# RMS norms of two transformer blocks: the last two chunks of squares join the VectorE sum, and TensorE sums one tile

### What is the reference?

```python
def rmsnorm(x, g):
    xf = x.astype(jnp.float32)
    y = xf * lax.rsqrt(jnp.mean(xf * xf, axis=-1, keepdims=True) + EPS)
    return (y * g.astype(jnp.float32)).astype(x.dtype)
...
def first_block(...):
    ...
        u = rmsnorm(h, g_ffn[l])
        hid = causal_dwconv(u @ w_up[l], ffn_conv_w[l])
        h = h + (jax.nn.silu(hid[..., :D_FF]) * hid[..., D_FF:]) @ w_down[l]
    return rmsnorm(h, g_final)
...
def second_block(...):
    ...
    for l in range(DEPTH_2):
        h = rmsnorm_2(x, norm_mix[l])
        proj = h @ w_in[l]
        ...
        x = x + merged @ w_out[l]
        h = rmsnorm_2(x, norm_ffn[l])
        g, u = jnp.split(h @ w_ffn_in[l], 2, axis=-1)
        x = x + (jax.nn.silu(g) * u) @ w_ffn_out[l]
    return x
```

### What was edited?

VectorE adds the squares of the last two chunks, too, to the tile `sqsum`. TensorE makes one product of the ones with that tile for each sum, in place of three products (one with `sqsum`, two with the squares of chunks 6 and 7). The sum stands behind the fifth chunk of the first bare panel, and no longer behind the third. The first norm's sum keeps its place.

```diff
             def sum_squares():
 
                 sums = 2 if n.final else 1
-                pe.wait_ge(S.n_part, t.up(S.n_part, DC // 2 - 1))
+                pe.wait_ge(S.n_part, t.up(S.n_part, DC // 2))
                 for b in range(sums):
-                    mm(X[b], ones[:], sqsum[:, b, :], start=True, stop=False)
-                t.up(S.n_square, DC // 2 - 1)
-                for i in range(2):
-                    pe.wait_ge(S.n_square, t.up(S.n_square))
-                    for b in range(sums):
-                        ins = mm(X[b], ones[:], tmp[1 + 2 * b][:, i, :], start=False, stop=(i == 1))
+                    ins = mm(X[b], ones[:], sqsum[:, b, :], start=True, stop=True)
                 ins.then_inc(S.n_summed, 1)
...
-            def opening(count, low=vl, sum_at=2, final=False):
+            def opening(count, low=vl, sum_at=4, final=False):
...
-                t.up(S.n_part)
+                t.up(S.n_part, 2)
                 ahead(done=1)
...
-                t.up(S.n_part, DC // 2 - 1)
+                t.up(S.n_part, DC // 2)
                 ahead(3, done=1)
...
             def gather(s, final=False, first=False):
 
-                dve.wait_ge(S.n_square, t.up(S.n_square))
+                dve.wait_ge(S.n_square, t.up(S.n_square, 2 if s == DC // 2 - 1 else 1))
...
-                if s == DC // 2 - 2:
-                    t.up(S.n_square, 2)
...
                     if g:
                         bare_low(s, g)
-                        if s < DC // 2 - 1:
-                            gather(s, final)
+                        gather(s, final)
...
-            for s in range(DC // 2 - 1):
+            for s in range(DC // 2):
                 gather(s, first=True)
```

### What did one profiled run look like?

How to read it: one execution, slowest core, us unless ns; L and a number is a source line. 1 busy time by engine, 2 the same in 40 slices (tenths; PEclk the granted TensorE clock), 3 DMA queues, 4 the chain that set the end, 5 groups by cost and what they waited for, 6 DMA issues and landing times.

```text
span 2626.2 us, 30117 instructions
## 1 busy us (share of the span) xinstructions
PE 2553.7 (97%) x12440; PEld 2088.4 (80%) x12440; DVE 1149.1 (44%) x1977; ACT 991.7 (38%) x1128; POOL 1082.5 (41%) x816
## 2 busy tenths in 40 slices
PE   7999999999999999989999999999999999999998
PEld 5887777878888787877788888888787778888887
DVE  6452353365424366987434111124698743411112
ACT  4523543343323454635434222235463543422220
POOL 4333334544545443213264444444321326444442
PEclk9999999999999999999999999999999999999999
DMA  4222222322333232222132222233222212222222
GB/s 160 80 79 66 82 80 81 96 97 82 98 99 98 90 97 69 73 64 66 49 96 96 97 96 96 97 97 97 69 73 65 65 50 95 97 97 96 96 96 80
DMA packets 209012, 226.81 MB, mean 86 GB/s; under 512 B 4482, under 2 KB 198236, under 8 KB 208748
## 3 DMA queue, kind: packets, MB, share of 16 engines
q1 hardware_dynamic: 208368, 224.74, 27.0%
q10 hardware_dynamic: 507, 0.15, 0.0%
HBM read 217.01 MB, written 2.10 MB: 83 GB/s over the span
## 4 chain that ended last, share of the span: by engine, by line
PE 80%; DVE 14%; ACT 4%; DMA 1%; issue 1%; SPq 0%; POOL 0%; DVEq 0%; ACTq 0%
PE psum L487 71%; PE psum L764 1%; PE psum L776 1%; PE psum L753 1%; DVE top L2059 1%; DVE attT L1744 1%; ACT wh L1029 1%; DVE ul L1935 1%; PE psum L635 1%; DVE score L2061 1%; DVE dec L1730 1%; DVE normed L1686 1%; DVE merged L1958 1%; DVE tmp L1822 1%; DVE tmp L1824 0%
## 5 line engine op out<-in xcount | busy, mean ns | idle before, releaser
L1599 POOL TENSOR_TENSOR wl<-raw,wh 128x512 fp32r<-128x512 f32 x812 | 1082.3, 1367 | 1519.0 <-ACT wh L1029 1387.3
L487 PE MATMUL psum<-uh,wh 128*128 128x512 f32 x2016 | 803.5, 399 | 13.1 <-DVE ul L1935 4.3
L487 PE MATMUL psum<-uh,wl 128*128 128x512 f32 x2016 | 789.5, 392 | 0.0
L487 PE MATMUL psum<-ul,wh 128*128 128x512 f32 x2016 | 789.0, 391 | 0.0
L1029 ACT CAST wh<-raw 128x2048 fp32r<-128x2048 f32 (+1 forms) x206 | 387.0, 1880 | 299.2 <-DMA raw<-in_w_ffn_out 120.0
L487 PEld LDWEIGHTS psum<-uh,wh 128*128 128x128 f32 x2016 | 380.9, 189 | 101.0 <-issue 13.7
L487 PEld LDWEIGHTS psum<-uh,wl 128*128 128x128 f32 x2016 | 380.5, 189 | 80.7
L487 PEld LDWEIGHTS psum<-ul,wh 128*128 128x128 f32 x2016 | 381.2, 189 | 77.9 <-issue 2.4
L487 PE MATMUL psum<-fh,wl 128*128 128x512 f32 x528 | 205.7, 390 | 0.0
L487 PE MATMUL psum<-fl,wh 128*128 128x512 f32 x528 | 205.7, 390 | 0.0
L487 PE MATMUL psum<-fh,wh 128*128 128x512 f32 x528 | 205.7, 390 | 0.0
(11 more groups left out here) (353 smaller groups left out, 3343.1 us busy)
## 6 DMA issues: line engine op xcount, KB each, us to landing
raw<-in_w_in SPq DMA_DIRECT2D x78, 1024.0 KB, 5.3
raw<-in_w_ffn_in SPq DMA_DIRECT2D x44, 1024.0 KB, 5.1
raw<-in_w_up SPq DMA_DIRECT2D x22, 1024.0 KB, 5.1
raw<-in_w_ffn_out SPq DMA_DIRECT2D x16, 1024.0 KB, 5.1
raw<-in_w_down SPq DMA_DIRECT2D x8, 1024.0 KB, 5.1
raw<-in_w_out SPq DMA_DIRECT2D x8, 1024.0 KB, 5.1
raw<-in_w_ffn_out SPq DMA_DIRECT2D x8, 768.0 KB, 4.4
raw<-in_w_o SPq DMA_DIRECT2D x4, 1024.0 KB, 5.2
```

Source lines behind the costliest of these rows:

```text
L487: ins = mm(dst, x, y, start=first and i == 0, stop=last and i == len(todo) - 1)
L1599: ins = nc.gpsimd.tensor_tensor(wl[p % 3][:, w], raw[p % 3][:, w], wh[p % 3][:, w].bitcast(F32), ALU.subtract)
```

### How fast was the old version?

| | |
|---|---|
| time, median of 3 runs | 2625.77 us (2624.51 to 2629.67) |
| span of the profiled execution | 2626.2 us |
| PE (TensorE products) busy | 2553.7 us, 97% |
| DVE (VectorE) busy | 1149.1 us, 44% |
| ACT (ScalarE) busy | 991.7 us, 38% |
| POOL (GpSimd) busy | 1082.5 us, 41% |
| chain that ended last, by engine | PE 80%, DVE 14%, ACT 4%, DMA 1%, issue 1% |

### What was expected?

TensorE was taken to bound the kernel around the norms: 12.0 us of removed products less 2.7 us of deductions left 9.3 us, giving 2616.5 us, between 2612.5 and 2621.0.

### Faster or slower?

New time over old: 1.0029, so close to no change.

| | before | changed |
|---|---|---|
| time, median | 2626.76 us (20 runs, 2621.35 to 2632.62) | 2633.39 us (20 runs, 2629.19 to 2639.18) |
| ratio, 95% interval | | 1.0029 (1.0024 to 1.0035) |
| span of the profiled execution | 2626.2 us | 2627.4 us |

The account below looks back on a forecast made before the run.

Parts of the forecast that it names:

- a wait of 1.7: Doubled norm: with four adds and twice the squares, TensorE may wait some 1.7 us, deducted from the gain.
- less 1 us in the first norm: First norm: adds coincide with GpSimd's work, may take 1.67 us each (the longest row), and may eat 1 us.
- Products removed: TensorE at each sum: two products of 0.86 us go, 1.72 us; seven sums give 12.0 us.
- The chain behind it hardly moves: Last norm: sum ends near 2261.1, root started at 2261.91 with ScalarE busy until then, so hardly any delay.
- Whatever its queue loses should leave the end as well: Around the norms: TensorE runs without idle time, so the 12.0 us of removed products should shorten the kernel.
- The way to the other side that was named: Every norm: 1.67 us adds delay sum and scaled activations, some 2.5 us per sum against 1.72 saved; about 2631 us; slower 0.03.

### Why was the prediction wrong?

The forecast was 9.3 us faster; the kernel became 6.63 us slower.

**The main cause of the loss is the late root of the doubled norm** (the first block's final norm and the second block's first, two sums at once): **the chain from that root on had no slack.** With that norm alone changed the kernel took 2633.83 us (before: 2627.16), the full loss; with that norm alone put back it took 2629.14. The root, second root, scaling and eviction (copying out) of the first bare pair must all be done before a pair of result buffers in PSUM is free for the third bare panel, and already before the change TensorE waited 1.37 us there. In the traces the distance from the root to the third panel's first product is the same in all kernels, so each microsecond by which the root comes late delays that product by as much, whatever TensorE saved in its own queue:

| doubled norm | first bare product to root, us | root to third bare panel, us | median time, us |
|---|---|---|---|
| before | 11.47 | 17.38 | 2626.6 to 2627.2 |
| five single norms changed, this one not | 11.47 | 17.38 | 2629.14 |
| all changed, this sum moved into the second bare panel | 16.18 | 17.38 | 2632.69 |
| all changed | 17.81 | 17.39 | 2633.39 |
| only this norm changed | 18.51 | 17.39 | 2633.83 |
| kernel before, only this sum moved into the second bare panel | 20.67 | 17.39 | 2636.94 |

The last row settles it: with no product and no add altered, a root 9.2 us later made the kernel 10.3 us slower. In the changed kernel the granted clock fell once more behind the wait at the third bare panel, to a mean of 0.52 from 938.40 to 941.70 (1.00 at that place before); that adds some 1.6 us, an estimate from 3.3 us at about half clock.

**The late root is less than the whole miss.** For the doubled norm the forecast had a gain of 1.7 us (two sums at 1.72, less a wait of 1.7), and changing it alone lost 6.67 us: 8.4 us of the miss. For the five single norms it had a gain of 7.6 us (five sums, less 1 us in the first norm), and changing them alone lost 1.98 us (interval: 0.3 gained to 4.5 lost): 9.6 us. The two parts come to 18.0 us where the whole miss is 15.9, which their intervals allow. So two steps failed, and the cause of the second is shown only in part.

**Products removed: right.** The forecast took 0.86 us for a product with the ones and 1.72 us saved for a sum. At the last norm the trace shows 1.71. TensorE's busy time fell by 9.9 us.

**"The chain behind it hardly moves": right for the norm it was read from, wrong for the doubled one.** This is the first step that failed, and with it the term of 1.7 us for TensorE's wait in the doubled norm. In the last norm the root came 8.56 us after the first bare product, before 8.48, because ScalarE was busy until then. In the doubled norm it came after 17.81 us in place of 11.47. The forecast allowed TensorE a wait of 1.7 us there, with no timeline of that norm behind it, and took the chain behind the sum as not delayed. The wait was 7.0 us, for three reasons that a single norm does not have. VectorE was still in the gather of the third pair when the residual's products ended and added the last pair 4.0 us after the first bare product started, before the change too, where the last norm needs 0.27. ScalarE had four squares to make. And two of VectorE's four added adds ran beside GpSimd at 1.63 us. Slow adds could have been seen there before the change: the forecast put its longest row, 1.67 us, in the first norm, but that row (907.14) and the other adds of 1.66 us are from the doubled norm, and in the first norm all adds took 0.69 us. Ahead of the root there had been some room: the sum's products ended near 914.6, while ScalarE loaded a table (rows of the kernel before, VectorE and then ScalarE):

```profile
905.45 1.66 DVE L1637 TENSOR_TENSOR sqsum<-sqsum,tmp 128x512 f32<-128x512 f32 x1
907.14 1.67 DVE L1639 TENSOR_TENSOR sqsum<-sqsum,tmp 128x512 f32<-128x512 f32 x1
...
914.97 1.28 ACT L1129 ACT_TABLE_LOAD   x1
916.27 0.69 ACT L1129 ACTIVATE root<-psum,small 128x512 f32<-128x512 f32 x1
```

These 1.7 us were all that a later sum could use. After the idle stretch TensorE's two products, and what followed, ran at half clock: granted 0.50, the 1.2 GHz level, from 916.59 to 921.07 (windows of the changed kernel; the columns are the busy time of PE, PEld, DVE, ACT and POOL with instruction counts, then the granted clock, DMA share and GB/s):

```profile
904.60:909.40 4.80, 4.80 (x22) 3.76 (x21) 3.35 (x4) 2.04 (x4) 4.42 (x3) 1.00 0.59 198
909.40:916.59 7.19, 0.16 (x2) 0.00 (x1) 6.00 (x7) 4.64 (x5) 3.76 (x3) 0.84 0.00 0
916.59:921.07 4.48, 4.48 (x7) 2.23 (x8) 1.09 (x1) 0.66 (x1) 2.29 (x2) 0.50 0.00 0
```

**"Whatever its queue loses should leave the end as well": the second step that failed, in the single norms too.** The five single norms (five sums, 8.6 us by the forecast) gave no gain: with them alone changed the ratio was 1.0008 (0.9999 to 1.0017), and with the last three alone 1.0010 (1.0001 to 1.0019). Two things are seen. TensorE, now earlier, waits longer for work that did not get as much earlier. In the trace with the five single norms changed it waits 3.4 instead of 2.1 us in the feed-forward norm of the first block, in front of the products of the scaled activations, 2.4 instead of 1.0 us at the same place in the first norm (where another wait is 1.3 us shorter), and 2.6 instead of 1.1 us for low parts of weights in the last three norms: some 3 to 4 us of the 8.6. The other 2.4 us in its list of waits for low parts lie behind the first norm and are not the change's: with only the doubled sum moved, and the first norm as before, TensorE waited 2.4 us there as well. And the mean granted clock over the runs is lower, 0.9914 against 0.9938. Among the 20 runs of the kernel before beside it, the time falls by about 1.5 us for each 0.001 of clock, so 0.0024 goes with some 3.6 us (an estimate from that slope). Together that is most of the 8.6 us. Which stretches lose the clock, and why these norms bring it about, was not shown. With the last three norms changed the clock fell as well, to 0.9927 from 0.9941, so the first two alone are not the cause.

**The way to the other side that was named** (late adds in every norm hold up the sum and then the scaled activations, 2631 us) had the mechanism and the direction, but spread it over all sums. In the trace only the doubled norm held up its sum, by 7.0 us, and its slow adds were two of four. A slower kernel had a chance of 0.03.

### What carries over to other kernels?

Before a place in the code that runs several times is priced from one of its instances, look up the one with the most work and the least slack: here the one with two sums on the same engines brought the loss, and the trace before the change already named it (TensorE waiting 1.37 us for the eviction behind the root). Work taken from the busiest engine is worth nothing where that engine's next stretch starts on a chain through other engines; a delay at the head of that chain, beyond its slack, delays the engine by as much. If a wait goes away and the time does not, follow the same chain to where the wait comes up again.

### What did the runs show of the hardware?

A VectorE add of 128 x 512 fp32 from SBUF took 0.69 us alone and 1.63 to 1.67 us beside GpSimd's subtraction of weights, whose group of four took 6.04 us in place of 5.03. A product with the ones over 512 columns in fp32 cost TensorE 0.86 us, against 0.23 us for one of the projections. Runs of one and the same kernel before lay between 2623.35 us at a mean granted clock of 0.997 and 2632.93 us at 0.992, so single runs differ by more than 0.1% together with the clock, without any change of the kernel.
